# Projecting eight sample rows in column groups of TensorE, and splitting one projection between two stages

## The edit

- The samples' rows of `va` and `vb` were the fifth tile of each quarter of the contraction: 8 columns of weights, 512 moving columns, 16 products in all. Now each of the eight contraction blocks goes to one of four column groups (weights padded to 32 columns with zeros), four blocks in a row, at the second and at the fourth quarter; ScalarE copies the four groups' partial sums out, and one more product with a 0/1 matrix adds them (`fold_samples`); ScalarE takes the eight rows from that.
- Of the gate `rb`, the front part makes tokens 0 to 255 alone. Tokens 256 to 519 are made in the expert stage, steps 7 to 10, one weight tile a step; the four tiles are loaded a second time. Their SiLU is made as a sigmoid and a product, and the part of the output norm that multiplies with it is put off for those columns.
- In the samples' state loop of the front part TensorE now has one projection for two samples, and the last two halves of value pages of sample 0 stand behind the loop.
- VectorE's key pairs: 12 instead of 14 ahead of the masks of the linear attention, 3 instead of 1 behind the output norm.

```diff
-FRONT_USES, PASS_USES = len(FRONT), 48
+FRONT_USES, PASS_USES, RB_USES = len(FRONT), 48, 4
+RB_AT = 7
...
+def rb_use(m):
+    return FRONT_USES + PASS_USES + m
...
+        xs_pad = states[:, 4].rearrange("p m e -> p (m e)").rearrange("p (k c) -> p k c", k=KD)
+        vs_sums = [arena[:, maps["states"][0] + 256 * c:maps["states"][0] + 256 * c + 512] for c in (5, 7)]
...
-            tile_items(S_RB + j, "rb", j)
+            items.append(("rb", j, 0))
+            ends[S_RB + j] = len(items)
...
+            if rb_use(0) <= n < rb_use(RB_USES):
+                return S_RB + n - rb_use(0)
...
-            stream(pq_use(0, 15), gate_use(1, 1, 0))
+            stream(pq_use(0, 15), gate_use(1, 0, 0))
             other_lists(0, 2)
-            stream(gate_use(1, 1, 0), gate_use(1, 2, 0))
+            stream(gate_use(1, 0, 0), gate_use(1, 2, 0))
...
-                    R = ROWS[j]
-                    c.also(A_, vab[0:R, j, o:o + 512], item_bank(i)[0:R, :], ACT.Copy, signal=proj_taken)
+                    out = vab[:, j, o:o + 512] if j < NT else vs_sums[kind == "va"]
+                    c.also(A_, out, item_bank(i), ACT.Copy, signal=proj_taken)
                 else:
-                    c.also(A_, srb[:, j, a:b], src, ACT.Silu, signal=proj_taken)
+                    a, b = PASS_COLS[0]
+                    c.also(A_, srb[:, j, a:b], item_bank(i)[:, 0:b - a], ACT.Silu, signal=proj_taken)
+
+            def take_sample_rows(n):
+                act.wait_ge(vs_ready, n + 1)
+                o = (512, 0)[n]
+                c.also(A_, vab[0:NB, NT, o:o + 512], bank[6 + n][0:NB, :], ACT.Copy, signal=vs_taken)
...
+            def rb_sigmoid(m):
+                a, b = PASS_COLS[1]
+                act.wait_ge(gate_ready, 16 + m + 1)
+                if m >= 2:
+                    act.wait_ge(rb_done, m - 1)
+                c.also(A_, rb_tmp[:, m % 2, 0:b - a], bank[4 + m % 2][:, 0:b - a], ACT.Sigmoid, signal=gate_taken)
...
+            c.then(V.tensor_copy, xs_pad[:, :, 0:NB], xn[:, :, SEQ:T], signal=xn_ready)
...
-            keys(14)
+            keys(12)
...
-                c.also(V.scalar_tensor_tensor, out=srb[:, h], in0=ob[:, h], scalar=vecs[:, V_OG:V_OG + 1], in1=srb[:, h],
+                (a, b), (a2, b2) = PASS_COLS
+                c.also(V.scalar_tensor_tensor, out=srb[:, h, a:b], in0=ob[:, h, a:b], scalar=vecs[:, V_OG:V_OG + 1], in1=srb[:, h, a:b],
                        op0=ALU.mult, op1=ALU.mult)
-                c.then(V.tensor_tensor, srb[:, h], srb[:, h], ob_tmp[:, h % 3], ALU.mult, signal=yb_ready)
+                c.also(V.scalar_tensor_tensor, out=srb[:, h, a2:b2], in0=ob[:, h, a2:b2], scalar=vecs[:, V_OG:V_OG + 1],
+                       in1=ob_tmp[:, h % 3, a2:b2], op0=ALU.mult, op1=ALU.mult)
+                c.then(V.tensor_tensor, srb[:, h, a:b], srb[:, h, a:b], ob_tmp[:, h % 3, a:b], ALU.mult, signal=yb_ready)
 
             for h in range(GH):
                 ob_norm(h)
                 keys(2)
-            keys(1)
+            keys(3)
...
+            def rb_rows(m):
+                a, b = PASS_COLS[1]
+                dve.wait_ge(gate_taken, 16 + m + 1)
+                silu = rb_tmp[:, m % 2, 0:b - a]
+                c.also(V.tensor_tensor, silu, silu, bank[4 + m % 2][:, 0:b - a], ALU.mult)
+                c.then(V.tensor_tensor, srb[:, m, a:b], srb[:, m, a:b], silu, ALU.mult, signal=rb_done)
+
             def pass_work(g):
 
                 step = g - PASS_AT
+                if 0 <= g - RB_AT - 2 < RB_USES:
+                    rb_rows(g - RB_AT - 2)
...
+            def fold_samples(n):
+
+                i = VB_ITEM + 5 * n + 4
+                pe.wait_ge(proj_taken, i + 1)
+                if n == 0:
+                    pe.wait_ge(qb_taken, 1)
+                    pe.wait_ge(qkstd, 8)
+                mm(bank[6 + n][0:NB, :], cst("own_head"), vs_sums[n], start=True, stop=True).then_inc(vs_ready, 1)
+
+            pe.wait_ge(xn_ready, KD + 1)
             for s0 in (S_VB, S_VA):
                 for q in range(4):
                     w = weights(FRONT.index(s0 + q)).rearrange("p (k c) -> p k c", k=2)
-                    for t in range(5):
-                        out = (item(made_items[0] + t) if q == 0 else bank[(made_items[0] + t) % 6])[0:ROWS[t], :]
+                    for t in range(NT):
+                        out = item(made_items[0] + t) if q == 0 else bank[(made_items[0] + t) % 6]
                         for kk in range(2):
                             k = 2 * q + kk
-                            last = mm(out, xn[:, k, t * P:t * P + ROWS[t]], w[:, kk], start=(k == 0), stop=(k == KD - 1))
+                            last = mm(out[:, :], xn[:, k, t * P:t * P + P], w[:, kk], start=(k == 0), stop=(k == KD - 1))
                         if q == 3:
                             last.then_inc(proj_ready, 1)
-                    if q < 3:
-                        last.then_inc(kstep, 1)
+                    if q % 2 == 1:
+                        out = item(made_items[0] + NT) if q == 1 else bank[(made_items[0] + NT) % 6]
+                        for k in range(2 * q - 2, 2 * q + 2):
+                            rows = slice(32 * (k % 4), 32 * (k % 4) + 32)
+                            wk = weights(FRONT.index(s0 + k // 2)).rearrange("p (k c) -> p k c", k=2)[:, k % 2]
+                            last = mm(out[rows], xs_pad[:, k], wk, start=(k < 4), stop=(k >= 4), skip_group_check=True)
+                            if k in (2 * q - 1, 3):
+                                last.then_inc(kstep, 1)
+                            elif k == KD - 1:
+                                last.then_inc(proj_ready, 1)
+                    if s0 == S_VA and q == 0:
+                        fold_samples(0)
                 made_items[0] += 5
...
-                project_half(S_KA + n // 2 if n < 8 else S_RB + (n - 8) // 2, n % 2)
+                if n < 8:
+                    project_half(S_KA + n // 2, n % 2)
+                else:
+                    project_half(S_RB + n - 8, 0, PASS_COLS[0])
...
-            late(8)
-            sample_values(0)
-            late(9)
-            sample_values(1)
-            for b in range(2, NB):
-                late(8 + b)
+            for b in range(0, NB, 2):
+                late(8 + b // 2)
                 sample_values(b)
-                if b < NB - 1:
-                    v_half(0, b + 1)
+                if b >= 2:
+                    v_half(0, b // 2 + 2)
+                sample_values(b + 1)
+            v_halves(0, 6, 8)
...
+            def rb_tiles(m):
+                a, b = PASS_COLS[1]
+                w = weights(rb_use(m)).rearrange("p (k c) -> p k c", k=KD)
+                if m < 2:
+                    pe.wait_ge(pq_taken, 15 + m)
+                else:
+                    pe.wait_ge(rb_done, m - 1)
+                for k in range(KD):
+                    last = mm(bank[4 + m % 2][:, 0:b - a], w[:, k], xn[:, k, a:b], start=(k == 0), stop=(k == KD - 1))
...
+                if 0 <= g - RB_AT < RB_USES:
+                    rb_tiles(g - RB_AT)
```

More of the change, by code:

```diff
@@ L123, in first_slot, with pass_use @@
     return RING_G * (i - 1 if t == NT - 1 and i > SAMPLE_ROUND else i)
+def pass_use(p):
+    return FRONT_USES + (PASS_USES + RB_USES) * p
+def rb_use(m):
+    return FRONT_USES + PASS_USES + m
 def gate_use(p, m, u):
-    return FRONT_USES + PASS_USES * p + 3 * m + u
+    return pass_use(p) + 3 * m + u
 def up_use(p, m):
-    return FRONT_USES + PASS_USES * p + 3 * m + 2
+    return pass_use(p) + 3 * m + 2
 def wo_use(p, i):
-    return FRONT_USES + PASS_USES * p + 24 + i
+    return pass_use(p) + 24 + i
 def pq_use(p, j):
-    return FRONT_USES + PASS_USES * p + 32 + j
+    return pass_use(p) + 32 + j
 CONSTS = {}
@@ L332, in build @@
         i16 = [arena[:, best_at + 512 * t + 256:best_at + 512 * t + 512].bitcast(U32).rearrange("p (j n) -> p j n", j=16) for t in range(5)]
+        rb_tmp = arena[:, best_at + 1536:best_at + 1536 + 2 * (2 * P + NB)].rearrange("p (u t) -> p u t", u=2)
         fin, fin_samples = arena[:, best_at:best_at + D], arena[:, best_at + D:best_at + 2 * D]
@@ L447, in build @@
         zb_ready, dec_l, dec_sp, dec_z, dec_arg, dec_w = (sem(n) for n in ("zb_ready", "dec_l", "dec_sp", "dec_z", "dec_arg", "dec_w"))
-        la_in, la_ready, gla_d, gla_e, gla_in = (sem(n) for n in ("la_in", "la_ready", "gla_d", "gla_e", "gla_in"))
+        la_in, gla_e, gla_in = sem("la_in"), sem("gla_e"), sem("gla_in")
         kd_tr, kd_rows, sc_ready, sc_done, u_ready, states_done, o_ready, o_taken = (
@@ L460, in build @@
         wo_ready, wo_taken = sem("wo_ready"), sem("wo_taken")
+        rb_done, vs_ready, vs_taken = sem("rb_done"), sem("vs_ready"), sem("vs_taken")
         rows_landed = sem("rows_landed")
@@ L478, in stream_tile @@
                 return FRONT[n]
-            m = (n - FRONT_USES) % PASS_USES
+            if rb_use(0) <= n < rb_use(RB_USES):
+                return S_RB + n - rb_use(0)
```

(60 more changed lines are left out.)

## The program it belongs to

```python
xn = rmsnorm(h, norm1_g)
z = xn @ w_in
qa, ka, va, qb, kb, vb, rb, ab, gza, gzb = jnp.split(z, _IN_SPLITS, axis=-1)
...
ya = sb_attend(qa, k_segs, v_segs, q_off, k_pos, sb_bias).reshape(bsz, t, SB_WIDTH)
ob, s_new = gla_scan(qb, kb, vb, log_a, s0)
yb = rmsnorm(ob, ob_norm_g).reshape(bsz, t, GLA_VW) * jax.nn.silu(rb)
ga = jax.nn.sigmoid(gza + b_gate[0])
gb = jax.nn.sigmoid(gzb + b_gate[1])
h = h + (ga * (ya @ w_up_a) + gb * (yb @ w_up_b)) @ w_o
h = h + peer(rmsnorm(h, norm2_g).reshape(bsz * t, D_MODEL), w_peer_q, peer_sub_keys,
             expert_u, expert_v).reshape(bsz, t, D_MODEL)
```

## The kernel as it stood

| before | |
|---|---|
| median of three runs | 2098.89 us |
| span of the profiled execution | 2094.6 us |
| TensorE (PE) busy | 1597.0 us, 76% |
| VectorE (DVE) busy | 1366.9 us, 65% |
| ScalarE (ACT) busy | 657.2 us, 31% |
| chain that ended last | DMA 39%, PE 35%, DVE 11%, issue 5%, POOL 5%, ACT 4% |
| value projections, L1783 (each of 80 products is two matmul instructions) | 160 instructions, median 592 ns |
| projections by tile, L1725 | 512 instructions, 385 ns |
| key pages, multiply L1262 and sum L1250 | 128 pairs, 1224 ns and 1215 ns |
| device memory traffic | 769.21 MB, mean 367 GB/s |

### One profiled run, no edit

The page is one execution under the profiler, slowest core; times in us unless marked ns, Lnnn a source line. Parts: engine busy times, 40 slices in busy tenths (PEclk is TensorE's granted clock), DMA queues, the critical chain, the costliest instruction groups (busy, mean ns, idle before and its releaser), DMA issues.

```text
span 2094.6 us, 23943 instructions
## 1 busy us (share of the span) xinstructions
PE 1597.0 (76%) x8018; PEld 735.3 (35%) x8018; DVE 1366.9 (65%) x2675; ACT 657.2 (31%) x1837; POOL 788.0 (38%) x881
## 2 busy tenths in 40 slices
PE   8999979999997777776788577666467658466686
PEld 6637634477254323333322133333012112112122
DVE  1688789876047776666555557778567787545543
ACT  3123144521022234444322323323233423223332
POOL 1232233322353443333334443444244444344541
PEclk9999989999998979989899799899768779798888
DMA  4677889998898999999999999999999999999993
GB/s 168 217 259 256 301 311 327 324 348 288 313 364 323 418 415 417 418 409 420 402 415 419 395 420 419 420 394 420 417 395 404 410 403 422 392 421 421 421 421 161
DMA packets 157019, 769.21 MB, mean 367 GB/s; under 512 B 26456, under 2 KB 26936, under 8 KB 89312
## 3 DMA queue, kind: packets, MB, share of 16 engines
q0 software_dynamic: 103072, 637.59, 75.7%
q1 hardware_dynamic: 53824, 130.10, 17.3%
HBM read 759.41 MB, written 5.58 MB: 365 GB/s over the span
## 4 chain that ended last, share of the span: by engine, by line
DMA 39%; PE 35%; DVE 11%; issue 5%; POOL 5%; ACT 4%; SPq 0%; POOLq 0%; DVEq 0%; ACTq 0%
DMA arena<-experts_in,arena 37%; PE bank L2177 9%; PE bank L1725 6%; DVE arena L193 5%; POOL arena L761 5%; DVE arena L1666 4%; PE bank L1783 3%; PE bank L1806 3%; PE bank L2032 3%; PE bank L2089 2%; PE bank L2155 2%; PE bank L2060 1%; ACT arena L1197 1%; DVE arena L1262 1%; PE bank L2044 1%
## 5 line engine op out<-in xcount | busy, mean ns | idle before, releaser
L2177 PE MATMUL bank<-arena 64*64 64x512 f32 x4096 | 633.3, 748 | 433.2 <-ACT arena L1197 423.5
L1666 DVE CUSTOM_DVE_ANT_0 arena<-arena 128x1024 f32<-128x1024 f32 x520 | 631.1, 1226 | 476.0 <-DMA arena<-experts_in,arena 464.7
L761 POOL DMA_INDIRECT arena<-experts_in,arena x520 | 597.0, 1148 | 829.8 <-PE bank L2177 703.3
L2177 PEld LDWEIGHTS bank<-arena 64*64 64x64 f32 x4096 | 158.3, 159 | 856.0 <-ACT arena L1197 612.4
L1186 ACT ACTIVATE arena<-arena 128x2 f32<-128x2 f32 x260 | 53.3, 205 | 893.2 <-DVE arena L1666 865.7
L721 POOL DMA_DIRECT2D arena<-cache_k_in x256 | 137.8, 538 | 358.0 <-DVE arena L1262 288.4
L1262 DVE TENSOR_TENSOR arena<-arena 128x1024 f32<-128x1024 f32 x128 | 156.4, 1224 | 23.2 <-DMA arena<-scratch_q 11.0
L1197 ACT ACTIVATE arena<-arena 128x64 f32<-128x64 f32 (+1 forms) x520 | 153.3, 343 | 8.4
L1250 DVE TENSOR_REDUCE arena<-arena 128x16 f32<-128x1024 f32 x128 | 155.2, 1215 | 0.0
L2032 PE MATMUL bank<-arena 128*128 128x256 f32 (+1 forms) x512 | 126.3, 404 | 10.9 <-DVE arena L193 6.7
L193 ACT ACTIVATE arena<-bank 128x260 f32<-128x260 f32 (+7 forms) x116 | 48.0, 427 | 267.3 <-PE bank L1725 107.4
(11 more groups left out here) (101 smaller groups left out, 1354.3 us busy)
## 6 DMA issues: line engine op xcount, KB each, us to landing
arena<-cache_k_in POOLq DMA_DIRECT2D x256, 256.0 KB, 5.1
arena<-w_stream_in SPq DMA_DIRECT2D x120, 512.0 KB
arena<-cache_v_in SPq DMA_DIRECT2D x160, 256.0 KB, 5.4
arena<-cache_v_in POOLq DMA_DIRECT2D x96, 256.0 KB, 5.5
arena<-experts_in,arena POOLq DMA_INDIRECT x520
arena<-xT_in SPq DMA_DIRECT2D x4, 520.0 KB, 6.6
arena<-scratch_q SPq DMA_DIRECT2D x1, 2048.0 KB
arena<-x_rows_in SPq DMA_DIRECT2D x2, 1024.0 KB
```

What stands on the lines that cost most here:

```text
L761: pool.indirect_dma_start(gring[:, s, :], None, A["experts"], bass.IndirectOffsetOnAxis(ap=rows, axis=0)).then_inc(g_landed[s], 16)
L1666: last = V.tensor_tensor_reduce(gring[:, s, 0:D], gring[:, s, 0:D], x_rows, 1.0, 0.0, ALU.mult, ALU.add, dot[:, s:s + 1])
L2177: last = mm(bank[2 * r + c2][out, :], diag[rows, s], gring[rows, s, cols], start=start, stop=True, skip_group_check=True)
```

## Expected

TensorE was taken to bound the front part, with VectorE close behind, and the transfers the expert stage. The terms -8 - 10 + 4 + 5 = -9 us gave 2090 us, range 2082 to 2098.

## On the chip

Run time stayed within half a per cent, down by 0.47%.

| | median of all runs | ratio of the runs to those of before | 95% interval |
|---|---|---|---|
| before | 2098.37 us | | |
| changed | 2088.68 us (2081.62 to 2094.78) | 0.9953 | 0.9931 to 0.9975 |

The changed kernel is 9.7 us faster; by the interval the gain is between 5 and 14 us. Its profiled execution took 2094.78 us, the longest of its six, with a span of 2093.1 us against 2094.6 before. So the spans of this pair hide most of the gain, and the stages have to be compared one by one, and over several profiles.

The account below looks back on a forecast made before the run.

Parts of the forecast that it names:

- Sample rows: Front part, value projections: samples' 32 instructions fall from 14.2 to 4 us, folds add 1.8 us; about 8 us saved.
- The loop of the samples' states: Front part: four half projections fall away, 15 us of TensorE, but VectorE needs 30 us for eight samples; 10 us saved.
- The moved key pairs: Ahead of the first attention sums: two pairs add 5 us to VectorE, the norm loses about 1 us; 4 us lost.
- The second load of the four weight tiles: Expert stage, where bytes set the time: four 0.52 MB tiles loaded again, 2.1 MB, cost 5 us.
- The way to the other side: Expert stage: half of TensorE's 24 us unhidden, 12 us more, front gains only 8: 2108 us; slower by over 0.2%: 0.07.

## Looking back

### Why the prediction was right, and which of its terms were not

The prediction was 2090 us, 9 us less than before, as the sum of four terms; measured were 2088.7 us and 9.7 us less. The main cause is TensorE's time taken out of the front part, where TensorE set the pace. The eight sample rows in column groups alone made the kernel 5.5 us faster (2091.9 against 2097.4 us, interval 3 to 8 us), and half of the `rb` projection moved to the expert stage alone made it 5.5 us faster by the ratio too (2092.4 us, 3 to 8 us). Both together, with VectorE's key pairs unmoved, had ratios of 0.9951 and 0.9943 in two sessions, 10.3 and 12.0 us: the two gains add up. That the forecast and the measured gain agree within 1 us is partly luck: the same changed kernel, timed a second time beside the kernel before, was 12.6 us faster by the medians.

**Sample rows, 8 us forecast: held within the noise.** The value projections shrank from 71.1 to 60.9 us, and the second fold behind them takes 0.95 us, so 9 us were won on the spot. With this part alone the first expert gather was issued at 633.5 us in place of 641.8, 8.3 us earlier in one profile of each. The median shows 5.5 us, and 8 is at the edge of its interval; this profile's last 1069 us were 3 us longer than before on the same work. The rule behind the term was eight instructions in four column groups in 1.0 us, read from value pages; here too eight took 1.00 us where full tiles take 0.43 us each. The Trainium skill says in TensorEngine Tiling (Array Packing), section Key Properties, that different tiles of the array can load weights and multiply in parallel; the trace agrees, with these 1.00 us.

**The loop of the samples' states, 10 us forecast, not the 15 of TensorE alone: the pace right, no term for the pages.** VectorE, with an update and a key pair of 3.66 us per sample, took over from TensorE's 5.74 us, as the term had it, and the loop went from 44.3 to 34.5 us. But the prediction had no waits for pages, and there are two. The first is at the loop's end. In one of the six profiles with the shorter loop VectorE waited only 0.15 us there, and that loop took 31.7 us, 12.6 less than before; in the other five it waited 2.6 to 4.1 us for value pages that TensorE lacked, and the loop took 34.1 to 35.6 us. So the 10 us came out as forecast because the loop could have given more and the pages took some 3 us of it. The second is behind the loop, between the samples' products and the first sums of the attention. VectorE's waits for key pages there were 0.6 and 1.1 us in the two profiles with the long loop, and 0 to 4.5 us (mean 2.5) in the six with the short one; with the key pairs at their old place the stretch took 48.3 and 48.7 us with the long loop and 49.3, 51.1 and 51.5 us with the short one. The shorter loop asks for the same pages in less time. These are the loop and the stretch behind it, first of the kernel before and then of the changed one:

```profile
253.00:302.00 49.00, 35.77 (x167) 16.68 (x168) 46.80 (x46) 22.86 (x42) 17.23 (x32) 0.88 0.97 362
...
205.00:253.00 48.00, 46.22 (x208) 28.23 (x208) 33.09 (x52) 7.18 (x15) 9.68 (x18) 1.00 0.84 297
```

```profile
236.00:292.00 56.00, 38.49 (x169) 15.94 (x168) 50.80 (x53) 22.88 (x42) 19.38 (x36) 0.78 1.01 378
...
205.00:236.00 31.00, 29.11 (x107) 12.68 (x105) 26.34 (x46) 1.54 (x4) 7.53 (x14) 1.00 0.91 308
```

Each line has the window and its length, the busy time of TensorE's matmuls and weight loads, VectorE, ScalarE and GpSimd, the granted clock, the DMA share and GB/s. The lower line of each pair is the loop: the DMA share rose from 0.84 to 0.91. The upper line is the stretch behind it, which was nearly full before, at 0.97, and is full now, at 1.01. TensorE's granted clock fell there from 0.88 to 0.78, but TensorE stood idle for 8.55 us at the end of that stretch, waiting for VectorE, so the clock did not set when the first sums began. The waits behind the loop, changed kernel, 236 to 292 us (who waited for whom: total us, times, longest):

```profile
PEld bank L1881 <- DMA arena<-cache_v_in: 15.6, 10, 3.3
...
DVE arena L1305 <- DMA arena<-cache_k_in: 3.0, 1, 3.0
DVE arena L202 <- PE bank L1881: 3.0, 1, 3.0
```

In the same stretch of the kernel before, 253 to 302 us, the weight loads waited 10.8 us for value pages and VectorE 0.6 us for key pages. The Trainium skill says in DMA: Bandwidth & Descriptors, section Issuing engines are not separate DMA queues, that transfers started by different engines run on the same 16 DMA engines and interleave. That agrees with the share of 1.01 here, where GpSimd issues key pages and SyncE value pages and weights.

How much of the loop's 10 us reached the expert stage isn't settled. In the one profile with this part alone 6.1 us were left at the first sums and 4.8 us at the first gather, but two profiles of the changed kernel differ by 7.6 us at that gather. Its runs were 5.5 us faster (3 to 8) while the second load took some 4.3 us back, which makes about 10 us (7 to 12) of the front part, as forecast.

**The moved key pairs, 4 us of loss forecast: no loss in the runs.** This is the term that failed. The prediction read rightly that two pairs stand 5 us in VectorE's way ahead of the first sums: between the samples' products and these sums three profiles with the pairs moved took 54.3 us on average, and three with the shorter loop and the pairs unmoved 50.6 us, 3.7 us less. It left out what the pairs had cost at their old place. Ahead of the masks VectorE was late once the value projections ended 9 us earlier; with the pairs gone it waited up to 2.75 us for TensorE there instead, and the samples' products started 1.6 us earlier on average (three profiles at 234.1, two at 235.7 us). Side by side the changed kernel took 2087.2 us, and with the pairs put back 2087.4 us; over both sessions the two differ by less than 1 us, uncertain by about 3. So the term was nearer to zero than to 4 us. Whether the 2 us between 3.7 and 1.6 were won back elsewhere, or were lost and don't show, stays open. The first gathers alone can't tell: they come at 631.3 us on average with the pairs moved and at 625.9 us with the pairs put back, but the three executions of the first group were all slower than the medians of their kernels, and one of the two others was the fastest of its six. If each gather is corrected by what its execution was off its kernel's median, both averages come to 628 us; that is an estimate, which puts the whole deviation ahead of the gather.

**The second load of the four weight tiles, 5 us of loss forecast: 4.3 us measured.** Five profiles with the load average 390.8 us from the first gather to the last product of pass 1's gates. The three without it, one of them with all of TensorE's added work and an eighth of the bytes, average 386.5 us, and the two groups don't overlap (390.0 to 391.8 and 385.7 to 387.1). Up to the end of the kernel the averages are 1457.3 and 1454.7 us, 2.6 us apart, since the last stretch scatters between 1063.8 and 1069.4 us on the same work. The transfers are full there, at a share of 1.01 and 420 GB/s, and 2.1 MB at that rate are 5 us.

**The way to the other side, 12 us of TensorE's work not hidden: did not come.** With an eighth of each of these loads and all 64 matmuls the stretch took 385.7 us, no more than before.

So the sum came out close with terms that were not all right. By the profiles (the first gather with each part alone, and the stretch up to the last gates) it reads -8.3 - 4.8 + 0 + 4.3 = -8.8 us, by the runs -5.5 - 9.8 + 0 + 4.3 = -11.0 us, where the 9.8 is the 5.5 us gained with the second load's 4.3 us added back; measured were 9.7 and 12.6 us. The two readings disagree on which of the first two terms fell short, and nothing here decides it. What is clear is that the 4 us of loss for the key pairs did not come, and that the waits for pages, which no term had, did.

### What to carry to other kernels

Where one engine sets the pace of a stretch, work out what the next engine needs for the same stretch, and then what the transfers need: a loop of 44 us that VectorE alone would have run in under 32 took 34 to 36 us in five of six profiles, since its pages came late. When work is moved within an engine's order, price both places, the one that it leaves and the one that it goes to. Work that doubles a load in a stage that is full of transfers costs its bytes there, 4 us here for 2.1 MB, and the matmuls that came with it were hidden. And compare a mark of two profiles only after asking how far two profiles of one kernel differ at it; where the runs say otherwise, the runs count.

### What the runs showed of the hardware that was not expected

The same instructions reach the same mark at different times. Up to the first gather the changed kernel and the one whose second weight loads were cut to 64 KB have identical work; the three profiles issue that gather at 627.6, 631.1 and 635.2 us. They part early in places where a transfer is waited for. Ahead of the first key projection behind the values, TensorE waited 1.46 us for a weight tile in the profile with the gather at 635.2 us, 0.55 us in the one at 627.6 and not at all in the one at 631.1; behind the loop of the samples' states VectorE waited 2.97, 2.41 (two waits) and 1.17 us for key pages, in the same order. At the end of that loop VectorE waited 0.15 us for value pages in one of the six profiles with the shorter loop, and 2.6 to 4.1 us in the others. In the runs the changed kernel spread over 12 to 13 us in each of its two sessions, and the order of two profiles says little where their kernels differ by less than that. Most of what sets these executions apart lies ahead of the first gather: in the four profiles of the changed kernel and of the one with the key pairs put back it is issued between 623.0 and 635.2 us, while what follows takes 1456.5 to 1459.4 us.
